# The second expert product with weights by tokens stationary and value rows moving

## The chip, the cores and the metric

One Trainium2 chip; the kernel runs on one of its cores. The metric is the device time of one execution in microseconds. It was taken three times, and once more under the hardware profiler, from which all rows below come.

## The reference

One layer of a hybrid model is run over 256 prompt tokens (with 16 meta tokens ahead of them) and 32 sample tokens: a layer norm, two recurrent branches, a projection and a second layer norm. What matters here is what follows, a mixture of 16,384 very small experts, and the last layer norm:

```
x = _layer_norm(DN_ALPHA * x + mix, ln1_g, ln1_b)
# _peer: 8 heads, 2 x 128 keys, the best 16 of 16 x 16 sums, g = softmax of them, e = expert numbers
a = gelu(einsum('thkd,td->thk', u_tab[e], xt))
ffn = einsum('thk,thkd->td', g * a, v_tab[e])
x = _layer_norm(DN_ALPHA * x + ffn, ln2_g, ln2_b)
```

`u_tab` and `v_tab` are 16,384 rows of 1,024 numbers, in fp32. The outputs are the normed rows `y_prompt` and `y_sample` and the states of the two branches.

## The kernel before, in words

The kernel does not gather expert rows. It computes gelu of all 16,384 products for all 288 tokens (the 16 meta tokens are dropped), multiplies by a gate that is zero where an expert was not chosen, and keeps the result as `store`, 128 partitions by 128 blocks by 288 tokens. The tables stream through SBUF in blocks of 128 experts (512 KB): 16 blocks of the query weights ("Q"), 128 blocks of `u_tab` (lines 756 and 826), then 128 blocks of `v_tab` (line 850). This last stretch is the second expert product, and it is what the diff turns round.

Every block goes through the same pipeline. SyncE loads it into one of four `raw` buffers (L484). ScalarE copies each half, 512 columns, into `parts` as fp32r (`high_part`, L907), the rounded part of the numbers. GpSimd subtracts it from `raw` (`low_part`, L1742), which leaves the rest as a second fp32r number. `parts` holds four halves. TensorE then makes three passes in place of one product of fp32: high by high, high by low, low by high. When a half is used, TensorE counts up `parts_used`, on which ScalarE waits to write that buffer again. The weights `store` are split in the same way, ScalarE writing `w_hi` (`w_high`, L1091) and VectorE `w_lo` (L1616), two blocks deep.

In the second product, `v_block` takes a piece of `parts`, 128 experts by 128 columns of the table, as the stationary operand, and moves the 288 tokens of `w_hi` or `w_lo` past it: 8 pieces by 3 passes are 24 matmuls of 288 columns for each block. The result is a sum over all 128 blocks in eight PSUM banks, columns of the model on the partitions and tokens along the row.

The norm wants tokens on the partitions. So at the end VectorE adds the residual, which it had made again from its two parts as `x1_t` (L1607, L1639), TensorE transposes (`y_transposes`, L879), and VectorE takes mean and variance of three tiles of tokens (128, 128, 32) one after the other (L1634, L1647, L1651). ScalarE scales two of these tiles (L1114), GpSimd adds the bias (L1752), and VectorE does this for the third (L1659). The last two blocks stand apart (`last_product`, L869), ordered so that half of the transposes come between them.

Engines run their own streams in program order and meet at semaphores only. The core of the second product is:

```
for (a, w) in ((0, w_hi), (0, w_lo), (1, w_hi)):
    vv = parts[:, (2 * s + c // 4) % 4, a, (c % 4) * P:(c % 4 + 1) * P]
    last = mm(v_bank(c)[:, 0:NP], vv, w[:, s, :], ...)
```

Three earlier places matter as comparisons: L730 and L737 (fp32 products with 512 moving columns; in L737 two matmuls with 48 stationary columns stand in different column groups of the array), L595 (four column groups of 32) and L774 (fp32, 128 and then 32 stationary columns).

Of the kernel before, what the change touches and what calls it, by code (L numbers as in the profile page):

```python
# [18 lines left out]
P = 128  # L19
D = 1024  # L20
# [25 lines left out]
LATE_TURNS = (NK - EARLY) // 4  # L46
UNITS = 6
# [22 lines left out]
def trunk(nc, x_prompt, x_sample, meta, state, cols_in, gcol_in, s5bc, rows_in, masks_in, consts_in,  # L70
          w_in, w_glu, w_out, keys_t, blocks,
          y_prompt, y_sample, hg_prompt, hg_sample, ssm_out):
    ctx = ExitStack()
    with ctx:
# [6 lines left out]
        def sem(name):  # L81
            return ctx.enter_context(nc.semaphore(name))
# [88 lines left out]
        w_hi = at("w_hi", 37728, [P, 2, NP], F32R)  # L171
        w_lo = at("w_lo", 38304, [P, 2, NP], F32R)
        w_end = at("w_end", 38880, [P, 2, NP], F32R)
        x1_t = at("x1_t", 40192, [P, DC, NP])
        rows_ln2 = at("rows_ln2", 42496, [P, 2, D])
        y_t = at("y_t", 0, [P, DC, NP])
        y_tok = at("y_tok", 4096, [P, 3, D])
# [70 lines left out]
        def v_bank(c):  # L248
            return bank[(c + 4) % 8]
# [34 lines left out]
        uv_landed = [sem(f"uv_landed{i}") for i in range(4)]  # L284
# [52 lines left out]
        x1t_ready = sem("x1t_ready")  # L337
        y_full = sem("y_full")
        yT_ready = sem("yT_ready")
        yj_full = sem("yj_full")  # L340
        rows2_sem = sem("rows2_sem")
        centred = sem("centred")
        scaled = sem("scaled")
# [61 lines left out]
        def _(sp):  # L405
# [81 lines left out]
            with sp.Fori(0, ROUNDS - 1, 1) as i:  # L487
                load_blocks(i)

            sp.wait_ge(x1t_ready, DC)  # L490
            for i in range(2):
                sp.dma_start(rows_ln2[:, i, :], rows_in[5 + i, :].partition_broadcast(P)).then_inc(rows2_sem, 16)
            for t in range(2):
                sp.wait_ge(y_out_ready, t + 1)
                sp.dma_start(y_prompt[P * t:P * t + P, :], y_tok[:, t, :]).then_inc(out_sem, 16)
            sp.wait_ge(y_last_ready, 1)
            sp.dma_start(y_sample, y_tok[0:NSAMP, 2, :]).then_inc(out_sem, 16)
            sp.wait_ge(out_sem, 16 * 13)
# [3 lines left out]
        def _(pe):  # L502
# [333 lines left out]

            def v_block(i, s, first=False):

                pe.wait_ge(wlo_ready, 2 * i + (s + 1))
                for c in range(DC):  # L840
                    if c % 4 == 0:
                        pe.wait_ge(lo_ready, 4 * i + (V_HALF + 2 * s + c // 4 + 1))
                    if first:
                        if c < 3:
                            pe.wait_ge(gate_scaled, 3 + LATE_TURNS * UNITS - 2 + c)
                        if c >= 4:
                            pe.wait_ge(gelu_done, 4 * V_ROUND + c - 3)
                    for (a, w) in ((0, w_hi), (0, w_lo), (1, w_hi)):
                        vv = parts[:, (2 * s + c // 4) % 4, a, (c % 4) * P:(c % 4 + 1) * P]
                        last = mm(v_bank(c)[:, 0:NP], vv, w[:, s, :], start=first and (a, w) == (0, w_hi), stop=False,  # L850
                                  skip_group_check=True)
                    if c % 4 == 3:
                        last.then_inc(parts_used, 1)

            v_block(0, 0, first=True)
            v_block(0, 1)
            with pe.Fori(1, NK // 2 - 1, 1) as i:
                for s in range(2):
                    v_block(i, s)

            def last_product(s, h):

                pe.wait_ge(wlo_ready, NK - 1 + s)
                pe.wait_ge(lo_ready, 8 * ROUNDS - 3 + 2 * s + h)
                hi, lo = (w_end[:, 0, :], w_end[:, 1, :]) if s else (w_hi[:, 0, :], w_lo[:, 0, :])
                for c in range(4 * h, 4 * h + 4):
                    for (a, w) in ((0, hi), (0, lo), (1, hi)):
                        vv = parts[:, 2 * s + h, a, (c % 4) * P:(c % 4 + 1) * P]
                        last = mm(v_bank(c)[:, 0:NP], vv, w, start=False, stop=False, skip_group_check=True)  # L869
                    if s:  # L870
                        last.then_inc(y_full, 1)

            def y_transposes(h):

                pe.wait_ge(yT_ready, 4 * (h + 1))
                for t, (t0, n) in enumerate(PTILES):
                    b = v_bank(3 * h + t)
                    for c in range(4):
                        last = nc.tensor.transpose(b[:n, c * P:(c + 1) * P], y_t[:, 4 * h + c, t0:t0 + n], ident[:, :])  # L879
                    last.then_inc(yj_full, 1)  # L880

            last_product(0, 0)
            last_product(1, 0)
            last_product(0, 1)
            y_transposes(0)
            last_product(1, 1)
            y_transposes(1)
# [3 lines left out]
        def _(act):  # L891
# [196 lines left out]

            def w_high(i, s):
                act.wait_ge(parts_used, 8 * i + (V_HALF + 2 * s + 2))  # L1090
                A(w_hi[:, s % 2, :], store[:, bass.ds(4 * i + s, 1), :].squeeze(1), ACT.Copy  # L1091
                  ).then_inc(whi_ready, 1)

            act.wait_ge(gate_scaled, 3 + LATE_TURNS * UNITS)
            for s in range(2):
                A(w_hi[:, s, :], store[:, s, :], ACT.Copy).then_inc(whi_ready, 1)
            late_gelus(V_ROUND - 1, [3])
            act.wait_ge(gelu_done, 4 * V_ROUND + 4)
            with act.Fori(0, NK // 4 - 1, 1) as i:
                for s in range(2, 6):  # L1100
                    high_part(i + V_ROUND, 2 * s)
                    high_part(i + V_ROUND, 2 * s + 1)
                    w_high(i, s)
            high_part(ROUNDS - 1, 4)
            high_part(ROUNDS - 1, 5)
            w_high(NK // 4 - 1, 2)
            A(w_end[:, 0, :], store[:, NK - 1, :], ACT.Copy).then_inc(whi_ready, 1)
            high_part(ROUNDS - 1, 6)
            high_part(ROUNDS - 1, 7)
            for t in range(3):  # L1110
                deviation(2, t)
                if t < 2:
                    act.wait_ge(centred, t + 1)
                    A(y_tok[:, t, :], y_tok[:, t, :], ACT.Copy, scale=rstd[:, 3 + t:4 + t]).then_inc(scaled, 1)  # L1114
# [3 lines left out]
        def _(dve):  # L1118
# [416 lines left out]
            dve.wait_ge(idx_ready, 3)  # L1535
            V.memset(flat[:, EARLY * NP:30688], 1.0)
# [56 lines left out]
            def w_low(b, s):  # L1593
                dve.wait_ge(whi_ready, b + (s + 1))
                V.tensor_tensor(w_lo[:, s, :], store[:, bass.ds(b + s, 1), :].squeeze(1),
                                w_hi[:, s, :].bitcast(F32), ALU.subtract).then_inc(wlo_ready, 1)

            for s in range(2):
                dve.wait_ge(whi_ready, s + 1)
                V.tensor_tensor(w_lo[:, s, :], store[:, s, :], w_hi[:, s, :].bitcast(F32),  # L1600
                                ALU.subtract).then_inc(wlo_ready, 1)
# [3 lines left out]
            dve.wait_ge(parts_used, V_HALF + 4)  # L1605
            for c in range(DC):
                V.tensor_tensor(x1_t[:, c, :], xw[:, 0, c, :].bitcast(F32), xw[:, 1, c, :].bitcast(F32),  # L1607
                                ALU.add).then_inc(x1t_ready, 1)
                dve.wait_ge(whi_ready, c + 3)
                V.tensor_tensor(w_lo[:, c % 2, :], store[:, c + 2, :], w_hi[:, c % 2, :].bitcast(F32),  # L1610
                                ALU.subtract).then_inc(wlo_ready, 1)

            def w_lows(i, slots):
                for s in slots:
                    dve.wait_ge(whi_ready, 2 * i + (s + 1))
                    V.tensor_tensor(w_lo[:, s, :], store[:, bass.ds(2 * i + s, 1), :].squeeze(1),  # L1616
                                    w_hi[:, s, :].bitcast(F32), ALU.subtract).then_inc(wlo_ready, 1)

            with V.Fori(DC // 2 + 1, NK // 2 - 1, 1) as i:
                w_lows(i, range(2))  # L1620
            dve.wait_ge(whi_ready, NK - 1)
            V.tensor_tensor(w_lo[:, 0, :], store[:, NK - 2, :], w_hi[:, 0, :].bitcast(F32),
                            ALU.subtract).then_inc(wlo_ready, 1)
            dve.wait_ge(whi_ready, NK)
            V.tensor_tensor(w_end[:, 1, :], store[:, NK - 1, :], w_end[:, 0, :].bitcast(F32),
                            ALU.subtract).then_inc(wlo_ready, 1)

            def halves(t):
                return [bank[(3 * i + t + 4) % 8][:PTILES[t][1], :] for i in range(2)]

            def half_stats(t, i):
                n = PTILES[t][1]
                dve.wait_ge(yj_full, 3 * i + t + 1)
                return V.bn_stats(stats[:n, 12 * t + 6 * i:12 * t + 6 * i + 6], halves(t)[i])  # L1634

            for i in range(2):
# [4 lines left out]
                if i == 0:  # L1641
                    for t in range(3):
                        half_stats(t, 0)
# [183 lines left out]
```

## Time and profile before

| | |
|---|---|
| median of 3 runs | 1219.55 us (1219.23 to 1220.08) |
| profiled execution | 1219.73 us, of which 1218.0 us are the span of its instructions |
| TensorE busy | 1164.7 us, 96% of the span |
| VectorE, ScalarE, GpSimd busy | 784.5, 556.7 and 820.2 us |
| moved by DMA | 172.55 MB, 142 GB/s in the mean |
| mean granted TensorE clock | 0.979 |

TensorE and its weight loads have rows of their own (PE, PEld) and overlap. A matmul's row lasts longer than the time until the next one may start, since matmuls are pipelined; the step from start to start is what a stream of them costs. A product of true fp32 operands shows as two matmul rows, one of fp32r operands as one. Forms such as "128*128 128x288" are the stationary rows by columns and then the moving operand.

### The profile page before, as it was taken

To read this page: it belongs to the slowest core of one execution; us is meant where nothing else is said; L and a number is where in the kernel's file an instruction comes from. 1 tells how busy PE (TensorE), PEld (TensorE's weight loads), DVE (VectorE), ACT (ScalarE), POOL (GpSimd) and SP (SyncE) were. 2 spreads that over 40 slices of the span, in tenths; PEclk is the share of its full clock that TensorE was granted. 3 is DMA by queue.
4 is the path that set the end of the run, shared out by engine and by line. 5 is a ranking of instruction groups with operands and counts; after the bars stand their busy time and mean duration, and the time that the engine had idled before them with its cause. 6 is when DMAs were issued, how large, how long until landed. Compare 5 with 4: busy or idle time off the path is not lost.

```text
span 1218.0 us, 25310 instructions
## 1 busy us (share of the span) xinstructions
PE 1164.7 (96%) x8561; PEld 1107.0 (91%) x8561; DVE 784.5 (64%) x1698; ACT 556.7 (46%) x1002; POOL 820.2 (67%) x617
## 2 busy tenths in 40 slices
PE   6999976989999999999999999999999999999995
PEld 4776874479899999999999999999999999999995
DVE  6999834439999999342899999953333333333336
ACT  4530131045576676776333333354555545455552
POOL 5505644067688888887555555588888888888884
PEclk9999977989999999999999999999999999999998
DMA  6512533044344445444333333344544454454542
GB/s 220 160 34 107 167 97 118 1 173 138 120 157 171 157 159 169 171 156 163 129 105 120 121 109 115 119 153 161 172 158 170 161 167 169 158 172 157 170 163 83
DMA packets 63767, 172.55 MB, mean 142 GB/s; under 512 B 10144, under 2 KB 19488, under 8 KB 63600
## 3 DMA queue, kind: packets, MB, share of 16 engines
q1 hardware_dynamic: 63728, 172.07, 42.1%
q8 instruction: 20, 0.33, 0.1%
q14 instruction: 19, 0.16, 0.0%
HBM read 167.11 MB, written 3.69 MB: 140 GB/s over the span
## 4 chain that ended last, share of the span: by engine, by line
PE 92%; DVE 2%; POOL 2%; SPq 1%; DMA 1%; issue 1%; ACT 1%; DVEq 0%; POOLq 0%
PE bank L850 33%; PE bank L756 26%; PE bank L826 13%; PE bank L539 6%; PE bank L812 5%; PE bank L730 2%; PE bank L613 1%; PE bank L561 1%; PE bank L774 1%; SPq L451 1%; PE bank L712 1%; POOL s_samp L1736 1%; POOL x_tok L1730 1%; DMA rows_emb<-in_rows 1%; PE bank L632 1%
## 5 line engine op out<-in xcount | busy, mean ns | idle before, releaser
L1742 POOL TENSOR_TENSOR parts<-raw,parts 128x512 fp32r<-128x512 f32 x544 | 719.6, 1328 | 283.6 <-ACT parts L907 282.2
L907 ACT ACTIVATE parts<-raw 128x512 fp32r<-128x512 f32 x544 | 343.5, 632 | 453.3 <-PE bank L850 199.0
L850 PE MATMUL bank<-w_hi,parts 128*128 128x288 f32 x2016 | 400.8, 295 | 0.0
L850 PEld LDWEIGHTS bank<-w_hi,parts 128*128 128x128 f32 x2016 | 322.6, 188 | 0.0
L756 PE MATMUL bank<-xw,parts 128*128 128x288 f32 x2304 | 311.4, 297 | 2.2 <-issue 1.1
L756 PEld LDWEIGHTS bank<-xw,parts 128*128 128x128 f32 x2304 | 310.0, 189 | 3.3 <-issue 3.2
L850 PE MATMUL bank<-w_lo,parts 128*128 128x288 f32 x1008 | 296.8, 294 | 0.0
L1616 DVE TENSOR_TENSOR w_lo<-store,w_hi 128x288 fp32r<-128x288 f32 x116 | 140.5, 1211 | 228.4 <-ACT w_hi L1091 228.4
L850 PEld LDWEIGHTS bank<-w_lo,parts 128*128 128x128 f32 x1008 | 189.0, 188 | 0.0
L826 PE MATMUL bank<-xw,parts 128*128 128x288 f32 x1152 | 171.2, 300 | 0.0
L826 PEld LDWEIGHTS bank<-xw,parts 128*128 128x128 f32 x1152 | 156.1, 188 | 0.0
L1555 DVE TENSOR_SCALAR hot<-bank,idx_t 128x128 f32<-128x128 f32 x288 | 97.8, 401 | 0.0
L812 PE MATMUL bank<-hot 128*128 128x128 f32 x576 | 76.0, 275 | 0.0
L812 PEld LDWEIGHTS bank<-hot 128*128 128x128 f32 x576 | 71.2, 191 | 0.1
L539 PE MATMUL bank<-x_t,w_ring 128*128 128x304 f32 x256 | 69.6, 433 | 1.7 <-ACT x_t L922 1.7
L539 PEld LDWEIGHTS bank<-x_t,w_ring 128*128 128x128 f32 x256 | 49.7, 196 | 19.7 <-issue 4.1
L1564 DVE TENSOR_TENSOR store<-store,bank 128x512 f32<-128x512 f32 x72 | 49.4, 687 | 24.0 <-issue 9.3
L1091 ACT ACTIVATE w_hi<-store 128x288 fp32r (+1 forms) x125 | 53.4, 427 | 0.0
L1550 DVE TENSOR_TENSOR hot<-bank,idx_t 128x512 f32<-128x512 f32 x72 | 49.2, 683 | 0.1
L1706 POOL TENSOR_TENSOR k_dec<-k_t,suf 128x512 f32<-128x512 f32 (+1 forms) x18 | 26.3, 1484 | 19.6 <-PE bank L613 17.7
L1514 DVE TENSOR_TENSOR tk_eq<-tk_eq,tk_idxf 128x512 f32<-128x512 f32 (+1 forms) x24 | 35.1, 1502 | 0.4
L1480 DVE MAX8 tk_val<-scores 128x8 f32<-128x128 f32 (+1 forms) x96 | 20.9, 276 | 21.2 <-ACT scores L1049 20.4
(316 smaller groups left out, 1010.0 us busy)
## 6 DMA issues: line engine op xcount, KB each, us to landing
raw<-in_blocks SPq DMA_DIRECT2D x272, 512.0 KB, 3.2
w_ring<-in_w_in SPq DMA_DIRECT2D x5, 2048.0 KB, 8.8
w_ring<-in_w_out SPq DMA_DIRECT2D x2, 2048.0 KB, 7.6
s_samp<-in_state SPq DMA_DIRECT2D x8, 256.0 KB, 6.9
rows_ln<-in_rows SPq DMA_DIRECT2D x4, 512.0 KB, 5.0
out_hg_sample<-s_samp SPq DMA_DIRECT2D x8, 256.0 KB, 3.7
wglu<-in_w_glu SPq DMA_DIRECT2D x1, 1024.0 KB, 10.0
rows_emb<-in_rows SPq DMA_DIRECT2D x2, 512.0 KB, 6.9
```

The source lines that it names most:

```text
L539: last = mm(b[:, 0:NT], w[:, c, m * P:(m + 1) * P], x_t[:, c, :], start=c == 0, stop=c == DC - 1)
L756: last = mm(b[:, 0:NP], w[:, a, :], xw[:, x, c, :], start=(c == 0 and (a, x) == (0, 0)), stop=(c == DC - 1 and a == 1))
L812: last = mm(b[:, v * P:(v + 1) * P], hot[:, u % 2, 0, v, :], hot[:, u % 2, 1, v, :], start=True, stop=True)
L826: last = mm(bank[s][:, 0:NP], w[:, a, :], xw[:, x, c, :], start=(c == 0 and (a, x) == (0, 0)), stop=(c == DC - 1 and a == 1))
L850: last = mm(v_bank(c)[:, 0:NP], vv, w[:, s, :], start=first and (a, w) == (0, w_hi), stop=False, skip_group_check=True)
L907: A(parts[:, q % 4, 0, :], raw[:, s % 4, (q % 2) * 512:(q % 2 + 1) * 512], ACT.Copy).then_inc(hi_ready, 1)
L1091: A(w_hi[:, s % 2, :], store[:, bass.ds(4 * i + s, 1), :].squeeze(1), ACT.Copy).then_inc(whi_ready, 1)
L1550: V.tensor_tensor(hot[:, k % 2, 0, :, :], wide_lanes, idx_t[:, 0, UNIT * k:UNIT * k + UNIT].unsqueeze(2).broadcast_to([P, UNIT, P]), ALU.i ...
L1555: last = V.tensor_scalar(hot[:, k % 2, 1, v, :], lanes, idx_t[:, 1, t:t + 1], idx_t[:, 2, t:t + 1], ALU.is_equal, ALU.mult)
L1564: V.tensor_tensor(st, st, bank[4 + k % 3][:, :].rearrange("p (t j) -> p j t", j=NK), ALU.mult).then_inc(gate_scaled, 1)
L1616: V.tensor_tensor(w_lo[:, s, :], store[:, bass.ds(2 * i + s, 1), :].squeeze(1), w_hi[:, s, :].bitcast(F32), ALU.subtract).then_inc(wlo_rea ...
L1742: G.tensor_tensor(parts[:, q % 4, 1, :], raw[:, q // 2 % 4, (q % 2) * 512:(q % 2 + 1) * 512], parts[:, q % 4, 0, :].bitcast(F32), ALU.subt ...
```

## The change

The second product is turned round. The weights of a block by 128 tokens are now stationary, and 512 columns of the table move: for each block 2 halves by 2 tiles of 128 tokens by 3 passes are 12 matmuls. The result lies with tokens on the partitions in four banks. The last 32 tokens are treated apart: their weights (`w_rows`) and the raw table stay fp32, and for each pair of blocks four matmuls of 32 stationary and 512 moving columns stand in the four column groups of the array and fill one bank (`last_rows`). A table block therefore stays in `raw` until those are done, and four more buffers, `raw_v`, make eight. The residual is no longer rebuilt: the rows `x_tok` are stored to a DRAM tensor `x1_rows` before the query product and loaded back as `x1_back` late in the second product. The norm reads the banks directly, with no transposes; the 32 tokens are finished under the last blocks, and the two tiles of 128 tokens follow.

```
+            def rows_product(s, t, h, first=False):
+                for n, (w, a) in enumerate(((w_hi, 0), (w_lo, 0), (w_hi, 1))):
+                    last = mm(Y_BANKS[t][h][:, :], w[:, s % 2, P * t:P * t + P], v_part(2 * s + h, a),
+                              start=first and n == 0, stop=False, skip_group_check=True)
+                return last
...
+            def v_block(i, s, first=False):
+                for h in range(2):
+                    v_split(i, s, h)
...
+                    for t in range(2):
+                        last = rows_product(s, t, h, first)
+                    last.then_inc(parts_used, 1)
+
+            def last_rows(i, pair, first=False):
+                pe.wait_ge(wrows_ready, 8 * i + (2 * pair + 2))
+                for g in range(4):
+                    s = 2 * pair + g % 2
+                    last = mm(Y_LAST[32 * g:32 * g + 32, :], w_rows[:, s, :],
+                              v_raw(s)[:, 512 * (g // 2):512 * (g // 2 + 1)], start=first, stop=False,
+                              tile_position=(0, 32 * g), skip_group_check=True)
+                return last
+
+            def v_blocks(i, first=False):
+                for pair in range(4):
+                    v_block(i, 2 * pair, first and pair == 0)
+                    v_block(i, 2 * pair + 1)
+                    last_rows(i, pair, first and pair == 0).then_inc(rows_used, 2)
...
+            i = NK // 8 - 1
+            v_block(i, 0)
+            v_block(i, 1)
...
+            for pair in range(4):
...
+                last = last_rows(i, pair)
+            last.then_inc(y_full, 1)
+            for s in range(2, 6):
+                v_block(i, s)
+            for s in (6, 7):
+                for h in range(2):
+                    v_split(i, s, h)
+                    last = rows_product(s, 0, h)
+                    if s == 7:
                         last.then_inc(y_full, 1)
...
+            for h in range(2):
+                for s in (6, 7):
+                    last = rows_product(s, 1, h)
+                last.then_inc(y_full, 1)
```

On the other engines (ScalarE, SyncE, VectorE, GpSimd in this order):

```
+                for s in range(2, 10):
+                    v_high(i, 2 * s)
+                    v_high(i, 2 * s + 1)
                     w_high(i, s)
+                    if s == 8:
+                        act.wait_ge(rows_used, 8 * i + 2)
+                    w_row(i, s)
...
+            for t, (t0, n) in enumerate(TILES):
+                sp.wait_ge(x1_ready, t + 1)
+                m = max(META - t0, 0)
+                sp.dma_start(x1_rows[t0 + m - META:t0 + n - META, :], x_tok[m:n, t, :]).then_inc(x1_stored, 16)
...
+            def load_rows(i, slots=range(8)):
+                for s in slots:
+                    if s % 2 == 0:
+                        sp.wait_ge(rows_used, 8 * i + (s + 2 - 8))
+                    sp.dma_start(v_raw(s), blocks[bass.ds(8 * i + (4 * V_ROUND + s), 1)].squeeze(0)
+                                 ).then_inc(uv_landed[s], 16)
...
+            for t, (t0, n) in enumerate(PTILES):
+                sp.dma_start(x1_back[:n, t, :], x1_rows[t0:t0 + n, :]).then_inc(x1_loaded, 16)
...
+            w_lows(NK // 8 - 1, [7])
+            for h in range(2):
+                dve.wait_ge(y_full, 2 + h)
+                link(sums(0, h, Y_BANKS[0][h][:, :]))
+                last = half_stats(0, h)
+            link(last)
+            variance(0)
+            dve.wait_ge(y_full, 4)
+            link(sums(1, 0, Y_BANKS[1][0][:, :]))
+            half_stats(1, 0)
+            dve.wait_ge(ln_std, 8)
+            link(V.reciprocal(rstd[:, 3:4], rstd[:, 3:4]))
+            V.tensor_scalar(shift[:, 0:1], mv[:, 0:1], rstd[:, 3:4], -1.0, ALU.mult, ALU.mult).then_inc(shifted, 1)
+            dve.wait_ge(y_full, 5)
+            link(sums(1, 1, Y_BANKS[1][1][:, :]))
+            link(half_stats(1, 1))
+            variance(1)
+            for h in range(2):
+                last = centre(1, h)
...
+            for h in range(2):
+                scale(1, h).then_inc(y_last_ready, 1)
...
+            pool.wait_ge(scaled, 1)
+            link(G.tensor_tensor(y_tok[:, 0, :], y_tok[:, 0, :], rows_ln2[:, 0, :], ALU.mult))
+            G.tensor_tensor(y_tok[:, 0, :], y_tok[:, 0, :], rows_ln2[:, 1, :], ALU.add).then_inc(y_out_ready, 1)
```

`sums` adds bank and residual in one VectorE instruction of 512 columns, `half_stats` takes the statistics of that half, `variance` joins the halves, `centre` and `scale` are one instruction of 512 columns each. `w_high` and `w_lows` handle 256 tokens in place of 288; `v_high` and `v_low` are `high_part` and `low_part` with eight raw buffers.

## Rows read from the trace of the kernel before

**Rows 1.** The page: busy time of the engines, and the chain's share by line.

```profile
PE 1164.7 (96%) x8561; PEld 1107.0 (91%) x8561; DVE 784.5 (64%) x1698; ACT 556.7 (46%) x1002; POOL 820.2 (67%) x617
...
PE bank L850 33%; PE bank L756 26%; PE bank L826 13%; PE bank L539 6%; PE bank L812 5%; PE bank L730 2%; PE bank L613 1%; PE bank L561 1%; PE bank L774 1%; SPq L451 1%; PE bank L712 1%; POOL s_samp L1736 1%; POOL x_tok L1730 1%; DMA rows_emb<-in_rows 1%; PE bank L632 1%
```

**Rows 2.** The chain in order of time: start us, us, what, count.

```profile
795.48 400.68 PE bank L850 x3024
1196.16 4.79 PE bank L869 x36
```

**Rows 3.** Groups by form, 800 to 1218 us: busy us, mean ns, idle before.

```profile
L850 PE MATMUL bank<-w_hi,parts 128*128 128x288 f32 x1993 | 396.2, 295 | 0.0
L1742 POOL TENSOR_TENSOR parts<-raw,parts 128x512 fp32r<-128x512 f32 x251 | 326.9, 1302 | 72.0 <-ACT parts L907 71.7
...
L907 ACT ACTIVATE parts<-raw 128x512 fp32r<-128x512 f32 x250 | 158.0, 632 | 197.4 <-PE bank L850 197.4
L1616 DVE TENSOR_TENSOR w_lo<-store,w_hi 128x288 fp32r<-128x288 f32 x116 | 140.5, 1211 | 228.4 <-ACT w_hi L1091 228.4
L1091 ACT ACTIVATE w_hi<-store 128x288 fp32r x123 | 52.6, 427 | 0.0
```

**Rows 4.** Windows: length, each engine's busy us (count), clock, DMA share, GB/s.

```profile
850.00:1000.00 150.00, 150.00 (x1134) 150.00 (x1133) 56.92 (x47) 75.66 (x143) 121.94 (x96) 1.00 0.49 165
```

**Rows 5.** Line 850, its high-part matmuls: ns min/median/max, first and last start.

```profile
L850 PE MATMUL bank<-w_hi,parts x2016: 288/294/300, 795.3 to 1195.9; 128*128 128x288 f32 x184
```

**Rows 6.** Line 730, fp32: durations, then the timeline of TensorE at 212 to 216.

```profile
L730 PE MATMUL bank<-w_ring,ohg_t x32: 592/592/697, 208.2 to 231.9; 128*128 128x512 f32 x32
...
211.69 3.60 PE L730 MATMUL bank<-w_ring,ossm_t 128*128 128x512 f32 x8
215.12 1.45 PE L730 MATMUL bank<-w_ring,ohg_t 128*128 128x512 f32 x3
```

**Rows 7.** Timeline of the weight loads of line 737, two column groups.

```profile
237.16 0.13 PEld L737 LDWEIGHTS bank<-w_ring,ohg_t 128*48 128x48 f32 x2 [0.30 <-issue]
237.59 0.13 PEld L737 LDWEIGHTS bank<-w_ring,ohg_t 128*48 128x48 f32 x2 [0.30 <-issue]
```

**Rows 8.** Line 595, four column groups of 32: durations, first and last start.

```profile
L595 PE MATMUL bank<-c_pow,w x256: 196/244/297, 63.5 to 70.4; 128*32 128x64 f32 x48, 128*32 128x128 f32 x32, 128*32 128x32 f32 x31, 128*32 128x96 f32 x17
```

**Rows 9.** Timeline where 128 stationary columns become 32 and 128 again.

```profile
272.07 0.50 PE L774 MATMUL bank<-keysT,q_peer 128*128 128x128 f32 x3
...
272.30 0.50 PE L774 MATMUL bank<-keysT,q_peer 128*128 128x128 f32 x2
...
272.50 0.11 PEld L774 LDWEIGHTS bank<-keysT,q_peer 128*32 128x32 f32 x1
...
273.29 0.27 PE L774 MATMUL bank<-keysT,q_peer 128*32 128x128 f32 x1
...
273.49 0.40 PE L756 MATMUL bank<-xw,parts 128*128 128x288 f32 x1
```

**Rows 10.** Timeline of the end.

```profile
1205.57 0.70 DVE L1634 BATCH_NORM_STATS2 small<-bank 128x6 f32<-128x512 f32 x1 [0.82 <-PE bank L879]
1206.30 0.21 DVE L1647 BATCH_NORM_AGGREGATE small<-small 128x2 f32<-128x12 f32 x1
...
1206.62 1.40 DVE L1651 SCALAR_TENSOR_TENSOR y_tok<-bank,small,rows_ln 128x512 f32<-128x512 f32 x2
...
1208.24 1.15 ACT L1114 ACTIVATE y_tok<-y_tok,small 128x1024 f32<-128x1024 f32 x1 [1.31 <-DVE small L1656]
...
1209.53 4.82 POOL L1752 TENSOR_TENSOR y_tok<-y_tok,rows_ln 128x1024 f32<-128x1024 f32 x2 [11.34 <-ACT y_tok L1114]
...
1213.28 2.15 DVE L1659 SCALAR_TENSOR_TENSOR y_tok<-y_tok,small,rows_ln 32x1024 f32<-32x1024 f32 x1
1215.45 0.34 SPq L497 DMA_DIRECT2D out_y_sample<-y_tok  x1
```

**Rows 11.** What SyncE's queue waited for, 800 to 1196 us: total, times, longest.

```profile
SPq L484 <- POOL parts L1742: 309.4, 122, 2.6
```

More of the change, by code:

```diff
@@ L246, in computed, with v_raw, v_part @@
                 eng.wait_ge(ps_full, sum(other[0] != "Q" for other in JOBS[:J[name] + 1]))
-        def v_bank(c):
-            return bank[(c + 4) % 8]
+        Y_BANKS = ((bank[4], bank[7]), (bank[5], bank[0]))
+        Y_LAST = bank[6]
+        def v_raw(s):
+            return (raw if s % 8 < 4 else raw_v)[:, s % 4, :]
+        def v_part(half, a):
+            return parts[:, half % 4, a, :]
         def readout(ins, *name):
@@ L835, in _ @@
             late_blocks(LATE_TURNS - 1, GATE_AT_END)
-            def v_block(i, s, first=False):
[L839 to L870, printed above, removed]
-                        last.then_inc(y_full, 1)
@@ L1117, in _ @@
+            late_deviation(0, 2)
+            late_deviation(1, 0)
+            act.wait_ge(shifted, 1)
+            A(y_tok[:, 0, :], y_tok[:, 0, :], ACT.Identity, bias=shift[:, 0:1], scale=rstd[:, 3:4]).then_inc(scaled, 1)
+            late_deviation(2, 1)
         @block.vector
@@ L1604, in _ @@
                 done += 1
[L1605 to L1611, printed above, removed]
@@ new lines, in w_lows, with sums @@
+                    V.tensor_tensor(w_lo[:, s % 2, :], store[:, bass.ds(8 * i + s, 1), 0:2 * P].squeeze(1),
+                                    w_hi[:, s % 2, :].bitcast(F32), ALU.subtract).then_inc(wlo_ready, 1)
+            with V.Fori(0, NK // 8 - 1, 1) as i:
+                w_lows(i, range(2, 10))
+            w_lows(NK // 8 - 1, range(2, 4))
+            def sums(t, h, b):
+                n = PTILES[t][1]
+                y = y_tok[:n, t, 512 * h:512 * (h + 1)]
+                return V.scalar_tensor_tensor(y, x1_back[:n, t, 512 * h:512 * (h + 1)], ALPHA, b, ALU.mult, ALU.add)
@@ new lines, in _ @@
+            link(last)
+            for h in range(2):
+                y = y_tok[:NSAMP, 2, 512 * h:512 * (h + 1)]
+                last = V.tensor_tensor(y, y, Y_LAST[64 * h + 32:64 * h + 64, :], ALU.add)
+            w_lows(NK // 8 - 1, [4])
+            link(last)
+            for h in range(2):
+                last = half_stats(2, h)
+            link(last)
+            variance(2)
+            w_lows(NK // 8 - 1, [5])
+            for h in range(2):
+                last = centre(2, h)
+            dve.wait_ge(ln_std, 7)
@@ new lines, in _ @@
+            half_stats(1, 0)
[6 more added lines that the diff above has]
+            variance(1)
+            for h in range(2):
+                last = centre(1, h)
+            dve.wait_ge(ln_std, 9)
+            link(V.reciprocal(rstd[:, 4:5], rstd[:, 4:5]))
@@ L1663, in _ @@
+            for h in range(2):
+                scale(1, h).then_inc(y_last_ready, 1)
         @block.gpsimd
```

207 lines of the change are left out of this document (109 added, 98 removed).

## The prediction, made before the changed kernel ran

> **What bounds the kernel now.** I read the page first: TensorE is busy for 96% of the span, and line 850, the second product, holds 33% of the chain, more than any other line [rows 1]. The chain in order of time then shows that this stretch is one piece: 3024 matmuls follow each other from 795.48 us for 400.68 us, and nothing else comes between [rows 2]. That is 132.5 ns a matmul, and 24 of them make 3.18 us for a block. The last two blocks, 48 matmuls at that step, would end at 1196.16 + 6.36 = 1202.5 us, so 128 blocks cost 407.0 us, and a tail of 15.5 us follows up to the end of the span at 1218.0. The windows confirm that TensorE never pauses and that its clock is granted in full [rows 4]. The other engines wait for it: ScalarE for 197 us, VectorE through ScalarE for 228 us, GpSimd for 72 us [rows 3], and SyncE's loads wait for GpSimd to free buffers, not for data [rows 11]. So the change is priced by TensorE's step in this stage, and after it by the tail.
>
> **What the stage will cost.** Per block there were 24 x 288 = 6912 moving columns in single passes. Now there are 12 x 512 = 6144, plus for each pair of blocks four fp32 matmuls of 512 columns, two rows each.
>
> The fp32 part first. A row of fp32 with 512 columns steps by (215.12 - 211.69) / 8 = 0.429 us [rows 6]. Two column groups run side by side at that same step: their weights load in pairs every 0.43 us [rows 7]. Four groups do so too: line 595 starts 256 rows in 6.9 us, and the quarter of them with 128 columns alone needs 64 x 0.107 = 6.8 us by the same rate, so the other three groups ride along for nothing [rows 8]. A pair's four matmuls therefore take 2 x 0.429 = 0.858 us, and 64 pairs 54.9 us. Ends: nothing less is possible for one group; one group after the other would be 3.43 us a pair. The rows speak for the low end.
>
> Next the change of shape, twice a pair. Between matmuls of 128 stationary columns line 774 steps by 0.11 us; from the last of them to the first load of 32 columns it takes 0.20 us, and back to 128 columns again 0.20 us, so the array is emptied each time, for 0.09 us [rows 9]. Behind it the weights are loaded in the open: the first fp32r matmul lasts 0.40 us against 0.295, and the first of 32 columns 0.02 us longer than its like. Together 0.09 + 0.02 + 0.09 + 0.105 = 0.31 us. Fifteen rounds have four pairs and the last round does all four at once, so 61 times 0.31 = 18.9 us. The low end would be nothing, if the loads were pulled ahead; no such crossing in the trace shows it.
>
> Then the price x of a single-pass matmul with 512 columns, of which there are 1536. No row has one. The nearest rows: an fp32 row of 512 columns steps by 0.429 us, so a single pass at twice that rate per column would be 0.2145. At the same rate 288 columns would be 0.121, yet they step by 0.1325: 11.8 ns more. If that extra belongs to each column, x = 0.1325 x 512 / 288 = 0.2356. If it belongs to each matmul, x = 0.2145 + 0.0118 = 0.2263. I take the second. A row lasts 288 to 300 ns [rows 5], so some come within 6 ns of the fast rate while their neighbours do not, which a fixed rate per column would not give; something that strikes once per weight load would. The ends stay in the range.
>
> The Trainium skill ("TensorE: Matmul & The Clock Gate", Back-to-back issue gap) gives N/2.4 + 2.5 ns at the full clock, 216 ns for 512 columns as an estimate, by which the sum below would come to 1215 us. The trace agrees for fp32 rows and not for fp32r, where the formula gives 122.5 ns and the rows 132.5.
>
> The same page (Part 3, Measured speedup) has three column tiles gain 2.38 in place of 3, against this change; at that efficiency the fp32 part would cost 14 us more and the sum 1245 us. The trace shows no such loss at four tiles [rows 8].
>
> So the stage is 1536 x 0.2263 + 54.9 + 18.9 = 421.4 us against 407.0: +14.4 us.
>
> **What else moves, and its cover.** ScalarE's work per block is 2 x 0.632 + 0.427 [rows 3] and one more small copy of 32 columns, bounded by another 0.427: 2.1 us under a block of 3.3. GpSimd needs 2 x 1.302 us a block. Its step of 1.6 us with its waits would make 6.4 us a pair, and TensorE now takes 24 x 0.2263 + 1.17 = 6.6 us, so it stays covered; uncovered it would set 6.4 us and change nothing. VectorE has one `w_lo` of about 1.2 us a block. The two-deep weights are freed at the end of a block and needed one block and one `last_rows` later, at least 3.8 us: 0.63 + 0.43 + 1.21 = 2.3 us fit. A pair of `raw` buffers is freed when `last_rows` is done and wanted again some three pairs, 20 us, later; the extra loads in the queue there, `x1_back` and the two bias rows, are about 2.1 MB, 13 us at the 165 GB/s of [rows 4], which was only 0.49 of the engines' time. The store of `x1_rows` stands ahead of the block loads in SyncE's queue, and what waits behind it is the fifth query block, wanted three blocks, 9.5 us, after its buffer is free, while 1.1 MB take 7 us at that rate. Both cost nothing; uncovered, a few us each. Work that leaves VectorE (`x1_t`) was covered before.
>
> **The tail.** Before it was 15.5 us behind the products: transposes and three tiles in a row, ending with the third tile's output, which takes 1218.0 - 1215.45 = 2.55 us [rows 10]. Now counted from the last product's end E: tile 0's banks are complete 12 matmuls earlier, at -2.7. Sum and statistics are 0.70 each, joining 0.32, then the same pair for the first half of tile 1 stands ahead in VectorE's queue (1.4), and 0.3 for reciprocal and shift: +0.7. ScalarE 1.15, GpSimd's two instructions 4.82, output 2.55: E + 9.3. Tile 1 on VectorE goes 0.70 + 0.70 + 0.32 + four halves of 0.70 + 0.2, ending at E + 8 with its output. But VectorE and GpSimd get in each other's way when both work from SBUF: line 1659, no wider than the two halves that line 1651 does in 1.40, takes 2.15 while GpSimd's 4.82 run [rows 10]. In strict turns, 4.82 + 2.8 from +1.9 gives E + 12.1. So 9.3 to 12.1 against 15.5: 3.4 to 6.2 us less. Against that, VectorE now norms the 32 tokens among the last four `w_lo`: ten instructions of about 0.7 and four of 1.2 make 11.8 us, and the last `w_lo` is needed 54 matmuls behind `y_full` 1, 12.2 us. It can be late by up to 2 us. I take 3 us less, of 1.4 to 6.2.
>
> **Sum.** 1219.73 (the profiled execution, 1218.0 of span and 1.7 around it, 0.2 above the median of the runs) + 14.4 - 3 = 1231 us.
>
> **Rivals.** *No extra at 512 columns* (the other sign): x near 0.2145. The stage is 329.5 + 73.8 = 403.3, so -3.7 - 3: 1213 us. The place is the stream inside each half, and it decides below x = 0.219, where the stage's loss equals the tail's gain. For it: fp32 rows show no extra. Against it: every fp32r row does. *An extra per column*: x = 0.2356, stage 435.7, +28.7 - 3: 1245 us. For it: each fp32r column moves twice the data in the same time; against it the spread of [rows 5]. *The four groups run one behind the other at 512 columns*: 64 x 2.57 = 165 us more, 1396; against it [rows 7, 8]; two at a time would be 55 us more, 1286.
>
> **How the numbers follow.** Extra per matmul (x 0.220 to 0.231, times 1222 to 1238): 0.45. Per column (0.231 to 0.238, up to 1249): 0.21. No extra (x under 0.217, down to 1209): 0.21. In between, x 0.217 to 0.220, the total lies within 0.2%, which is 2.4 us and about what a measurement of this kernel can tell from no change: 0.10. Groups not four at once: 0.03. So faster 0.21, same 0.10, slower 0.69. The likeliest gives 1231, with its own range 1222 to 1238; since both signs hold chance, 1212 to 1246 leaves out the groups' rival and the far ends of the two others, under 0.2.
>
> **What the profile after will show.** Matmuls of 128x512 in fp32r stepping by about 226 ns (215: the faster rival; 236: the slower); groups of eight fp32 rows in 0.86 us, with about 0.2 us of emptying on each side; pairs of blocks every 6.6 us; TensorE waiting for nothing between 795 us and the last round; some 12 us from the last matmul to the end. The prediction is wrong if x is not near 0.226, if TensorE waits for `parts`, `w_lo` or loads inside the rounds, or if the crossings are hidden.

## The result and the profile after

The changed kernel takes 1241.0 us in the median, 1240.5 to 1242.2, of three executions (a fourth, 1861.9 us at a mean granted clock of 0.594, is left out); the ratio to the kernel before, run beside it, is 1.0175 with a 95% interval of 1.0157 to 1.0194. It is slower by some 21 us, where 11 were forecast.

The page of the changed kernel, its first line:

```profile
PE 1181.5 (95%) x7513; PEld 991.2 (80%) x7513; DVE 785.9 (63%) x1692; ACT 567.9 (46%) x1129; POOL 823.9 (67%) x617
```

TensorE is still the bound, with fewer matmuls that keep it busy for longer than in [rows 1]. The chain of the changed kernel in order of time (start us, us, what, count) shows the stage's new shape, where before there was one piece [rows 2]:

```profile
800.81 5.67 PE bank L878 x24
807.47 5.67 PE bank L878 x24
...
1199.81 3.57 PE bank L902 x32
1203.38 11.12 PE bank L878 x48
```

A pair of blocks comes every 6.67 us, of which 5.67 are the 24 single-pass matmuls (L878) and 1.0 the fp32 ones (L902); the forecast was 6.6. Before, a pair cost 6.36. The matmuls' own rows, by line (ns min/median/max, first and last start), and one crossing in the timeline:

```profile
L878 PE MATMUL bank<-parts,w_hi x1024: 387/389/795, 794.2 to 1224.6; 128*128 128x512 f32 x171
...
L902 PE MATMUL bank<-raw,w_rows x256: 592/592/617, 799.7 to 1201.1; 128*32 128x512 f32 x128
```

```profile
805.64 0.39 PE L878 MATMUL bank<-parts,w_hi 128*128 128x512 f32 x1
805.86 0.39 PE L878 MATMUL bank<-parts,w_lo 128*128 128x512 f32 x1
806.09 0.39 PE L878 MATMUL bank<-parts,w_hi 128*128 128x512 f32 x1
806.41 1.07 PE L902 MATMUL bank<-raw,w_rows 128*32 128x512 f32 x8
807.40 0.50 PE L878 MATMUL bank<-parts,w_hi 128*128 128x512 f32 x1
807.74 0.39 PE L878 MATMUL bank<-parts,w_lo 128*128 128x512 f32 x1
807.97 0.63 PE L878 MATMUL bank<-parts,w_hi 128*128 128x512 f32 x2
```

A single-pass matmul of 512 columns steps by 0.22 to 0.23 us (805.64, 805.86, 806.09; 807.74, 807.97), 0.228 in the mean of the rounds. From the last of them to the fp32 set it is 0.32, 0.09 over the step. The eight fp32 rows begin at 806.41, and the next single-pass row at 807.40: 0.99, that is two steps of 0.43 and 0.13 more. Then the first single-pass matmul holds the array for 0.34 in place of 0.23, 0.11 more, since its weights came in the open, with no matmul running over the load. The crossing there and back is the sum of the three, some 0.34, and 24 x 0.228 + 0.86 + 0.34 = 6.67 us.

Inside the rounds TensorE waits for nothing, though one row seems to say otherwise. The waits from 795 to 1199 us, and GpSimd's low parts at the same place in the timeline:

```profile
PEld bank L878 <- POOL parts L1852: 47.0, 56, 0.8
```

```profile
803.14 5.38 POOL L1852 TENSOR_TENSOR parts<-raw_v,parts 128x512 fp32r<-128x512 f32 x4 [1.12 <-ACT parts L1147]
...
807.40 0.19 PEld L878 LDWEIGHTS bank<-parts,w_hi 128*128 128x128 f32 x1 [0.84 <-issue]
```

In 56 pairs the profile puts the idle time before the first weight load to GpSimd. But `parts` holds four halves, so the low part that is wanted at 807.40 is the first of the four that run from 803.14, done some 2.9 us earlier; and the crossing costs the same here, where the profile names no releaser.

The last round is another matter. Timeline of the changed kernel, TensorE, VectorE and ScalarE picked out:

```profile
1211.29 3.47 DVE L1707 SCALAR_TENSOR_TENSOR y_tok<-y_tok,small,rows_ln 32x512 f32<-32x512 f32 x2
...
1215.06 0.40 ACT L1151 ACTIVATE w_hi<-store 128x256 fp32r<-128x256 f32 x1
1215.47 1.28 ACT L1184 ACT_TABLE_LOAD   x1
1216.77 0.20 ACT L1184 ACTIVATE small<-small 32x1 f32<-32x1 f32 x1
1217.00 0.15 DVE L1735 RECIPROCAL small<-small 32x1 f32<-32x1 f32 x1 [2.24 <-ACT small L1184]
1217.19 0.42 DVE L1681 TENSOR_TENSOR w_lo<-store,w_hi 128x256 fp32r<-128x256 f32 x1
...
1217.67 0.80 PE L878 MATMUL bank<-parts,w_hi 128*128 128x512 f32 x1 [3.18 <-DVE w_lo L1681]
1218.26 0.63 PE L878 MATMUL bank<-parts,w_lo 128*128 128x512 f32 x1
1218.69 1.05 PE L878 MATMUL bank<-parts,w_hi 128*128 128x512 f32 x2
```

Read it backwards from 1217.67: TensorE was idle for 3.18 us for a `w_lo`. That instruction stood in VectorE's queue behind a reciprocal, which waited 2.24 us for a square root, which stood in ScalarE's queue behind the last halves of the table and a load of its function table. Ahead of the reciprocal, centring the 32 tokens had taken 3.47 us while GpSimd's low parts ran; alone, in the reordered run below, it takes 1.39. The windows show what came of the pause (length, busy us and count of PE, PEld, DVE, ACT, POOL, then the granted clock):

```profile
1214.00:1218.00 4.00, 0.82 (x4) 0.40 (x3) 1.73 (x4) 2.42 (x4) 3.11 (x3) 0.94 0.00 0
1218.00:1222.00 4.00, 4.00 (x12) 3.13 (x12) 1.71 (x4) 0.00 (x0) 0.00 (x0) 0.63 0.16 37
```

The clock had been granted in full up to the pause; behind it, it stood at the lower level, 1.2 GHz, for most of the second window, and the steps are 0.43 us (1218.26 to 1218.69) in place of 0.23. Last, the end:

```profile
1221.55 0.69 DVE L1692 SCALAR_TENSOR_TENSOR y_tok<-x_back,bank 128x512 f32<-128x512 f32 x1 [2.29 <-PE bank L878]
...
1223.58 0.69 DVE L1696 BATCH_NORM_STATS2 small<-y_tok 128x6 f32<-128x512 f32 x1
...
1227.77 2.34 POOL L1861 TENSOR_TENSOR y_tok<-y_tok,rows_ln 128x1024 f32<-128x1024 f32 x1 [10.65 <-ACT y_tok L1189]
...
1228.02 5.38 DVE L1707 SCALAR_TENSOR_TENSOR y_tok<-y_tok,small,rows_ln 128x512 f32<-128x512 f32 x2
...
1230.18 2.67 POOL L1862 TENSOR_TENSOR y_tok<-y_tok,rows_ln 128x1024 f32<-128x1024 f32 x1
...
1233.51 1.42 DVE L1713 SCALAR_TENSOR_TENSOR y_tok<-y_tok,small,rows_ln 128x512 f32<-128x512 f32 x2
1234.29 0.36 SPq L534 DMA_DIRECT2D out_y_prompt<-y_tok  x1
1234.69 0.43 SPq L532 DMA_DIRECT2D out_y_prompt<-y_tok  x1
1235.16 0.45 SPq L534 DMA_DIRECT2D out_y_prompt<-y_tok  x1
```

The same kind of VectorE pair that took 1.40 us when it read a bank [rows 10] took 5.38 here, reading SBUF while GpSimd's two instructions ran. Its two halves, in a timeline cut between them:

```profile
1228.02 2.63 DVE L1707 SCALAR_TENSOR_TENSOR y_tok<-y_tok,small,rows_ln 128x512 f32<-128x512 f32 x1
...
1230.57 2.82 DVE L1707 SCALAR_TENSOR_TENSOR y_tok<-y_tok,small,rows_ln 128x512 f32<-128x512 f32 x1
```

Each ends some 0.54 us behind one of GpSimd's two (1230.65 against 1230.11, 1233.39 against 1232.85), and GpSimd's second takes 0.33 longer than its first: the engines went by turns. The last matmul starts at 1224.56, so the products end at 1224.79 and 13.9 us follow.

### The profile page after: what moved, and what is told of

Same layout as the page of the kernel before. It is cut to its first block, busy times and chain, and to the rows that moved or that the text cites. A ratio compares the mean times of both kernels' runs of the same rounds, so it can differ in the third digit from the quotient of the medians.

```text
span 1238.7 us, 22936 instructions
## 1 busy us (share of the span) xinstructions
PE 1181.5 (95%) x7513; PEld 991.2 (80%) x7513; DVE 785.9 (63%) x1692; ACT 567.9 (46%) x1129; POOL 823.9 (67%) x617
## 4 chain that ended last, share of the span: by engine, by line
PE 92%; DVE 2%; POOL 2%; SPq 1%; DMA 1%; ACT 1%; issue 1%; DVEq 0%; POOLq 0%
PE bank L878 29%; PE bank L794 25%; PE bank L864 12%; PE bank L577 6%; PE bank L850 5%; PE bank L902 5%; PE bank L768 2%; PE bank L651 1%; PE bank L599 1%; PE bank L812 1%; PE bank L750 1%; SPq L461 1%; POOL s_samp L1837 1%; POOL x_tok L1831 1%; PE bank L670 1%
## 5 line engine op out<-in xcount | busy, mean ns | idle before, releaser
L1843 POOL TENSOR_TENSOR parts<-raw,parts 128x512 fp32r<-128x512 f32 x288 | 386.5, 1352 | 206.7 <-ACT parts L959 205.7
L878 PE MATMUL bank<-parts,w_hi 128*128 128x512 f32 x1024 | 334.8, 398 | 3.2 <-DVE w_lo L1681 3.2
L1681 DVE TENSOR_TENSOR w_lo<-store,w_hi 128x256 fp32r<-128x256 f32 x126 | 150.7, 1196 | 260.0 <-ACT w_hi L1151 260.0
L959 ACT ACTIVATE parts<-raw 128x512 fp32r<-128x512 f32 x292 | 184.2, 633 | 253.0 <-PE bank L864 142.0
L878 PEld LDWEIGHTS bank<-parts,w_hi 128*128 128x128 f32 x1024 | 192.8, 188 | 94.2 <-POOL parts L1852 47.0
L878 PE MATMUL bank<-parts,w_lo 128*128 128x512 f32 x512 | 200.0, 391 | 0.0
L1852 POOL TENSOR_TENSOR parts<-raw_v,parts 128x512 fp32r<-128x512 f32 x128 | 168.6, 1320 | 46.5 <-ACT parts L1147 42.5
L1852 POOL TENSOR_TENSOR parts<-raw,parts 128x512 fp32r<-128x512 f32 x128 | 167.9, 1315 | 46.1 <-ACT parts L1147 39.2
L1147 ACT ACTIVATE parts<-raw_v 128x512 fp32r<-128x512 f32 x128 | 80.9, 632 | 106.9 <-PE bank L878 106.9
L1147 ACT ACTIVATE parts<-raw 128x512 fp32r<-128x512 f32 x124 | 78.4, 632 | 99.8 <-PE bank L878 99.3
L878 PEld LDWEIGHTS bank<-parts,w_lo 128*128 128x128 f32 x512 | 96.6, 189 | 18.1
L1151 ACT ACTIVATE w_hi<-store 128x256 fp32r (+1 forms) x126 | 50.6, 402 | 0.0
```

Of the source, the lines that this page charges most:

```text
L878: last = mm(Y_BANKS[t][h][:, :], w[:, s % 2, P * t:P * t + P], v_part(2 * s + h, a), start=first and n == 0, stop=False, skip_group_check= ...
L959: A(parts[:, q % 4, 0, :], raw[:, s % 4, (q % 2) * 512:(q % 2 + 1) * 512], ACT.Copy).then_inc(hi_ready, 1)
L1147: A(v_part(q, 0), v_raw(s)[:, (q % 2) * 512:(q % 2 + 1) * 512], ACT.Copy).then_inc(hi_ready, 1)
L1681: V.tensor_tensor(w_lo[:, s % 2, :], store[:, bass.ds(8 * i + s, 1), 0:2 * P].squeeze(1), w_hi[:, s % 2, :].bitcast(F32), ALU.subtract).th ...
L1843: G.tensor_tensor(parts[:, q % 4, 1, :], raw[:, q // 2 % 4, (q % 2) * 512:(q % 2 + 1) * 512], parts[:, q % 4, 0, :].bitcast(F32), ALU.subt ...
L1852: G.tensor_tensor(v_part(q, 1), v_raw(q // 2)[:, (q % 2) * 512:(q % 2 + 1) * 512], v_part(q, 0).bitcast(F32), ALU.subtract).then_inc(lo_re ...
```

## The experiments

My theory on what the change costs: the extra of a single-pass matmul belongs to the matmul, the fp32 set to its 512 columns, the crossing to the change of shape; the rest is the last round and the end. The first five kernels tell the parts of a block apart, the other four undo what went wrong. The times of the first five are of one execution each, so what they show is read from their traces.

**The 32 tokens' matmuls left out** in the first fifteen rounds (the function is then one wait and one count):

```
-                    last_rows(i, pair, first and pair == 0).then_inc(rows_used, 2)
+                    pe.wait_ge(wrows_ready, 8 * i + (2 * pair + 2))
+                    pe.sem_inc(rows_used, 2)
```

> Leaves out the fp32 matmuls of the last 32 tokens in the first fifteen rounds (60 of 64 pairs; only the last round's blocks count for these tokens). My theory: a pair costs 24 matmuls of about 0.2275 us, 5.46 us, and the other 1.21 us of the measured 6.67 are two fp32 steps (0.87) and two crossings (0.34); without both, 5.46 us a pair, 60 x 1.21 = 72 us less, near 1169 us. Rival, crossings cost nothing and the matmuls themselves are dearer: about 0.87 us a pair less, near 1189. Rival, GpSimd becomes the bound as in the last round, four low parts of 1.42 us: 5.67 us a pair, near 1181.

Measured: 1171.7 us. Its chain shows the stage as one piece again:

```profile
795.75 335.17 PE bank L878 x1464
```

That is 0.2289 us a matmul and 5.49 us a pair. GpSimd is not the bound, but it is near: its busy time in a window of 150 us was 144, though no wait of TensorE is put down to it.

**The same matmuls twice**, without a further crossing (the 32 tokens are summed twice):

```
+                    last_rows(i, pair, first and pair == 0)
-                    last_rows(i, pair, first and pair == 0).then_inc(rows_used, 2)
+                    last_rows(i, pair).then_inc(rows_used, 2)
```

> Runs the four fp32 matmuls of each pair twice in a row in the first fifteen rounds, with no further crossing (the 32 tokens are summed twice). My theory: four column groups run side by side, so the second set adds two steps of 0.43 us: 0.87 us a pair, 60 pairs, 52 us more, near 1293 us, and the pair takes 7.53 us. Rival, the whole 1.21 us belongs to the matmuls and nothing to crossing: 72 us more, near 1313. Rival, the groups run one after the other but hidden behind other waits: 3.4 us a pair, over 1400.

Measured: 1294.8 us. Its chain:

```profile
901.08 5.71 PE bank L878 x24
906.79 1.85 PE bank L902 x16
```

A pair takes 7.56 us, 0.89 more than 6.67: 0.86 for two more fp32 steps (1.85 against 0.99), and some 0.03 of slower matmuls around them. Four groups of 512 columns do run side by side. With 6.67 - 5.49 = 1.18 from the run before, 1.18 - 0.86 = 0.32 is left for the crossing, about what [rows 9] gave.

**Twice as many matmuls of half the width:**

```
+                    for k in range(2):
+                        last = mm(Y_BANKS[t][h][:, 256 * k:256 * k + 256], w[:, s % 2, P * t:P * t + P],
+                                  v_part(2 * s + h, a)[:, 256 * k:256 * k + 256], ...)
```

> Each single-pass matmul of 512 moving columns becomes two of 256, so there are 3072 of them in the stage. My theory: an extra of about 13 ns belongs to each matmul, whatever its width, so 256 columns step by 0.120 us, a block takes 24 x 0.120 = 2.88 in place of 2.73 us: 0.15 x 128 = 20 us more, near 1261 us. Rival, the extra belongs to each column (0.443 ns a column): 0.1135 us a step and no change, 1241 us.

Measured: 1258.9 us, of which a pair takes 6.94:

```profile
906.21 5.95 PE bank L879 x48
912.15 0.99 PE bank L904 x8
```

5.95 / 48 is 0.124 with the crossing's part in it, 0.120 without. Three widths now lie on one line, within 1 ns: 256 columns 0.120, 288 columns 0.1325, 512 columns 0.228. At 0.419 ns a column, half the step of an fp32 row [rows 6], they would be 0.107, 0.121 and 0.2145, so 12 to 13 ns come with each matmul whatever its width. The rival, an extra per column, is out.

**Fewer stationary columns** (64 tokens are left out from the second block on):

```
-                    last = mm(Y_BANKS[t][h][:, :], w[:, s % 2, P * t:P * t + P], v_part(2 * s + h, a), ...)
+                    m = P if first else 96
+                    last = mm(Y_BANKS[t][h][0:m, :], w[:, s % 2, P * t:P * t + m], v_part(2 * s + h, a), ...)
```

> The two tiles of 128 tokens use 96 stationary columns in place of 128 from the second block on (64 tokens are left out). Theory A: the extra of 13 ns is a toll on each matmul, whatever is loaded: step 0.227 us, no change, 1241 us. Theory B: the extra is the time in which the next weights' load takes reads from the moving stream, so it goes with the columns loaded: 10 ns, step 0.224 us, 1536 x 3.3 ns = 5 us less, near 1236 us.

Measured: 1244.6 us; a pair takes 6.70:

```profile
902.96 5.71 PE bank L879 x24
908.67 0.99 PE bank L903 x8
```

Not less but a little more: with a crossing of 0.32 a step is (6.70 - 0.86 - 0.32) / 24 = 0.230. The extra does not shrink with the columns loaded, which speaks against theory B. Theory A is nearer, but it did not foresee the 2 ns more, and what the toll is stays open.

**The kernel before with 256 tokens** in its second product (the last 32 left out but for the first and the last two blocks):

```
+                        m = NP if first else 2 * P
+                        last = mm(v_bank(c)[:, 0:m], vv, w[:, s, 0:m], ...)
```

> The kernel before, with 256 moving tokens in place of 288 in its second product from the second block up to the last two (the last 32 tokens are left out there). My theory: a step of 256 columns costs 0.120 us in this order of operands too, so a block takes 2.88 in place of 3.18 us: the 32 tokens cost 0.30 us a block in the old order, 125 x 0.30 = 37 us less, near 1182 us. Rival, the extra goes with the columns: 0.1178 us a step, 2.83 us a block, near 1175. Rival, GpSimd's two low parts of 1.3 to 1.4 us a block begin to bind: no less than 1190.

Measured: 1180.7 us against 1219.7 beside it. Its chain:

```profile
795.65 361.53 PE bank L851 x3024
```

0.1196 us a matmul, 2.87 us a block: the last 32 tokens cost 0.31 us a block in the old order.

**VectorE's order in the last round:** the weights of the last two blocks before the norm of the 32 tokens goes on.

```
-            w_lows(NK // 8 - 1, [5])
+            w_lows(NK // 8 - 1, [5, 6, 7])
             for h in range(2):
                 last = centre(2, h)
...
-            w_lows(NK // 8 - 1, [6])
...
-            w_lows(NK // 8 - 1, [7])
```

> In the last round VectorE makes the weights of the last two blocks before it goes on with the norm of the 32 tokens, so TensorE no longer waits for the square root behind ScalarE's queue. My theory: the wait of 3.3 us before the last two blocks and the half clock behind it (some 1.6 us) go, about 1 us of waiting for GpSimd's low parts comes in their place, and the 32 tokens' last steps now stand ahead of tile 0 in VectorE's queue: 3 us less in all, near 1238 us, with the granted clock at its high level from the last crossing on. Rival: GpSimd's eight low parts in a row bind the last blocks anyway, under 1.5 us less, near 1240.

Measured: 1240.7 us, ratio 1.0170 (1.0153 to 1.0187): the time doesn't set it apart from the changed kernel. The trace does. TensorE's pause is 1.0 us, and the clock keeps its level; centring the 32 tokens now runs behind GpSimd's low parts and is short:

```profile
1218.80 0.50 PE L878 MATMUL bank<-parts,w_hi 128*128 128x512 f32 x1 [1.00 <-DVE w_lo L1681]
1219.13 0.39 PE L878 MATMUL bank<-parts,w_lo 128*128 128x512 f32 x1
```

```profile
1218.67 1.39 DVE L1707 SCALAR_TENSOR_TENSOR y_tok<-y_tok,small,rows_ln 32x512 f32<-32x512 f32 x2
```

```profile
1218.00:1222.00 4.00, 3.20 (x14) 2.67 (x15) 3.93 (x7) 0.92 (x2) 0.47 (x1) 1.00 0.02 4
```

From the last crossing back to the last matmul's start it is 1205.2 to 1222.8, 17.6 us, against 1203.3 to 1224.6, 21.3, in the changed kernel: 3.7 us less. But to the end of the span it is 33.6 against 35.4: half of the gain is lost again, since tile 0's first sum now waits for the 32 tokens' last steps in VectorE's queue. My 3 us were too many; the rival's number came out, for another reason than the rival's. The edit moves the weights ahead of the centring and of the reciprocal, so it does not tell which of the two cost how much.

**Tile 0 of the norm on VectorE alone:**

```
-            V.tensor_scalar(shift[:, 0:1], mv[:, 0:1], rstd[:, 3:4], -1.0, ALU.mult, ALU.mult).then_inc(shifted, 1)
+            for h in range(2):
+                link(centre(0, h))
+            for h in range(2):
+                scale(0, h).then_inc(y_out_ready, 1)
```

(ScalarE's and GpSimd's instructions on tile 0 go, and its output is issued ahead of tile 1's.)

> Tile 0 of the last norm is finished on VectorE alone, so GpSimd does nothing behind the last low part. My theory: VectorE's two centring instructions took 5.4 us in place of 1.4 because GpSimd's two ran at the same time; without these, VectorE has 2.8 us more to do and 4 us less to wait, and the end comes some 2.5 us earlier, near 1239 us. Rival: centring is slow by itself and VectorE is now the only queue: no change or 1 us more.

Measured: 1239.9 us, ratio 1.0167 (1.0150 to 1.0184), again inside the other's interval. In its trace the last matmul starts at 1226.5 and the span ends at 1238.1: 11.6 us, where the changed kernel has 14.2, so 2.5 less as expected, and centring is short again, reading SBUF with GpSimd out of the way:

```profile
1228.04 1.54 DVE L1704 SCALAR_TENSOR_TENSOR y_tok<-y_tok,small,rows_ln 128x512 f32<-128x512 f32 x2
...
1231.06 0.36 SPq L530 DMA_DIRECT2D out_y_prompt<-y_tok  x1
...
1234.21 1.42 DVE L1710 SCALAR_TENSOR_TENSOR y_tok<-y_tok,small,rows_ln 128x512 f32<-128x512 f32 x2
1234.99 1.00 SPq L533 DMA_DIRECT2D out_y_prompt<-y_tok  x2
```

That the number came out is in part luck. The theory's own terms, 2.8 us more to do and 4 less to wait, make 1.2, and VectorE does end 1.2 us earlier (9.2 us behind the last matmul's start against 10.4). The other 1.3 are the outputs: tile 0's is on its way at 1231.06, where in the changed kernel it is issued at 1234.69, between the two halves of tile 1, though GpSimd had finished it at 1232.85. From VectorE's end to the end of the span it is 2.5 us here and 3.8 there.

**The fp32 sets of two pairs together**, with one crossing for four blocks:

```
-                    last_rows(i, pair, first and pair == 0).then_inc(rows_used, 2)
+                    if pair % 2:
+                        last_rows(i, pair - 1, first and pair == 1).then_inc(rows_used, 2)
+                        last_rows(i, pair).then_inc(rows_used, 2)
```

(Besides, the late loads are spread over five rounds, and in the last round the fp32 set comes two blocks later and VectorE makes the last two blocks' weights before it centres the 32 tokens.)

> The fp32 matmuls of two pairs of blocks stand together, so there is one crossing there and back for four blocks in place of two; the late loads of residual and bias are spread over five rounds, and the last round does its fp32 part two blocks later. My theory: 30 crossings of 0.34 us go, 10 us less, near 1231 us. Rival: four loads now start at once, and each is wanted before it lands; TensorE waits in each round and the gain is lost, 1241 us or more.

Measured: 1232.4 us, ratio 1.0104 (1.0087 to 1.0121), 9 us less than the changed kernel, and no wait for loads. Its chain has four blocks in 13.02 us, 0.3 less than two pairs of 6.67:

```profile
900.41 11.17 PE bank L880 x48
911.58 1.85 PE bank L904 x16
```

Thirty crossings at 0.3 are 9 us, but the sum behind the total has other terms too. From the first product to the last it is 12.0 us less than in the changed kernel, of which some 3 belong to the last round, where the pause is 1.0 us and the clock keeps its level, as in the reordered run. Two things take part of it back: as there, the last matmul's start is followed by 16.0 us in place of 14.2, and the first product started 1.7 us later, which is no part of the edit.

**That and tile 0 on VectorE together:**

> The two edits before this one together. If they add up, some 12 to 13 us less than the changed kernel, near 1228.5 us, still above the kernel before, since a block then costs 2.73 + 0.43 + 0.09 = 3.25 us against 3.18, 8 us in 128 blocks, which the shorter end does not give back. If the loads run late, above 1238.

Measured: 1229.7 us, ratio 1.0083 (1.0067 to 1.0100). They add up, and in the trace 13.5 us follow the last matmul's start, 2.5 less than without the second edit. It is the best of the turned-round versions and still slower than the kernel before.

## Why the prediction was right, and where its size was off

The direction and the range held, and the mechanism of the stage was the one forecast. The time itself, 1241.0, lies above 1222 to 1238, the range of the case that came true, and nearer to the 1245 of the per-column rival: the number alone would have spoken for the wrong rival, and only the steps in the trace and the half-width run tell them apart. Term by term, the changed kernel's profile against the sum:

- *The single-pass matmul.* x was put at 0.2263, on the ground that the extra belongs to each matmul. It is 0.228 in the rounds; 1536 times 1.7 ns is 2.6 us. The half-width run shows the ground itself, with 0.120 us at 256 columns. The Trainium skill's formula ("TensorE: Matmul & The Clock Gate", Back-to-back issue gap) gives, as estimates, 216 ns at 512 and 109 at 256; the traces have 12 and 11 more, and 10 more at 288. So the faster rival fell, and the per-column one too.
- *The fp32 set.* 0.86 us a pair, as forecast, with four groups at once: the run with the set doubled added 0.86 to the set. The rival of groups one behind the other fell, and of the loss that the same page of the Trainium skill has for three column tiles (Part 3, Measured speedup) this trace shows none.
- *The crossing.* 0.31 forecast, 0.34 by the timeline, 0.32 by the runs with the set left out and doubled, 0.3 by the run with half as many. At 0.34 it is 1.8 us more than in the sum.
- *The covers* held: no wait for `parts`, weights or loads between the first pair and the last round.
- *The end* is the step that failed in size. The prediction had "late by up to 2 us" for the last `w_lo`, and took 3 us less in all. Ahead of the last product it counted VectorE's instructions, but not the one wait among them: the reciprocal for the 32 tokens needs ScalarE's square root, which stands behind the last four halves of the table, two copies of weights and a table load in ScalarE's queue. Nor did it count that centring these tokens meets GpSimd's low parts, 3.47 us in place of 1.4. From 1203.3 to 1224.8 the last 72 matmuls took 21.5 us, where 72 x 0.228 and the open load make 16.5: 5.0 us late, the pause and the clock's lower level behind it. The reordered run takes 3.7 of them away.
- *Behind the products* 13.9 us follow where 12.5 were in the sum. The strict turns of VectorE and GpSimd came true: 7.6 us were counted from GpSimd's start to VectorE's end, and 7.2 passed (1227.77 to 1234.93). But GpSimd started 3.0 us behind the last product in place of 1.9. The prediction counted one sum and one statistic of tile 0 behind its full banks; the first bank is full only three matmuls before the second, so all four of these instructions, 2.7 us from 1221.55 on, stood there. And the outputs took 3.8 us in place of 2.55, with tile 0's held back in SyncE's queue. The run with tile 0 on VectorE bears out the turns and the outputs, each with about half of its 2.5 us.

Sum: 14.4 + 2.6 + 1.8 + 5.0 = 23.8 for the products and 13.9 - 15.5 = -1.6 behind them, 22 us; the profiled execution shows 20.8, since its first product began 1.2 us earlier than before. That start lies between 794.2 and 796.3 us in the eleven traces of this case and is no part of the change.

Where did the gain go that turning round might have brought? Without the last 32 tokens, a block costs 2.75 us turned round and 2.87 in the old order: half as many matmuls, each with its toll of 12 to 13 ns. That is 0.12 us for the new order. But the 32 tokens cost (6.67 - 5.49) / 2 = 0.59 us a block in the new order and 0.31 in the old, where they only make each moving operand 32 columns longer. The balance is 0.15 us a block against the change, 20 us in 128 blocks. Even with no crossing at all, 12 x 0.228 + 0.43 = 3.17 us would only equal the old 3.18. So the stage has nothing to gain here; a version that beats the kernel before would have to win at the end, and no run shows one.

## What to carry to other kernels

Price an order of operands by its leftover tile as well: a remainder of 32 that rides along as more moving columns costs its columns, while as a stationary tile of its own it costs a full pass of the moving operand (here shared by four groups) and two crossings of the array's shape. Collect such odd shapes and pay the crossing once for several blocks. And where an engine's queue feeds TensorE, put nothing in it that waits for another engine ahead of the feeding instruction: here the weights stood behind a reciprocal of 0.15 us and a slowed centring, and TensorE was done 3.7 us sooner once they were moved ahead. Last, look at the order in which finished outputs are issued: one that is ready can stand behind one that is not.

## What the runs showed that was not expected

- In a pause of 3.2 us in TensorE, after more than 400 us at full clock, the granted clock fell to the lower level: the next steps were 0.43 us in place of 0.23. Behind the pause of 1.0 us in the reordered run it was at 1.00.
- The toll of a single-pass fp32r matmul is the same at 256, 288 and 512 moving columns (12 to 13 ns) and does not shrink at 96 stationary columns in place of 128 (0.230 us a step). It is there in both orders of operands. fp32 rows show no such extra: those of 512 columns step by 0.429 us and those of 304 columns (L539 of the kernel before) by 0.256, in proportion to their columns within 2 ns. Its cause stays open.
- Two VectorE instructions on SBUF beside two of GpSimd's each waited for one of them: 5.38 us, against 1.54 alone. The same holds in small for `w_lo`, 0.42 us when GpSimd was idle (1217.19) and 1.2 to 1.3 beside the low parts in the rounds.
